# Gate convolutions on GpSimd, DeltaNet gates woven into attention, and a final norm applied while tokens are turned

### What is the reference?

```python
def trunk_layer(x, cond, lp, ctx):
    ...
    x = x + 0.5 * g1 * swiglu(h, lp['ffn1_w1'], lp['ffn1_w3'], lp['ffn1_w2'])
    h = rms_norm(x, lp['norm_mix']) * (1.0 + scm) + shm
    out, k_new, v_new, s_new = token_mix(h, lp, ctx)
    x = x + gm * out
    h = rms_norm(x, lp['norm_ffn2']) * (1.0 + sc2) + sh2
    x = x + 0.5 * g2 * swiglu(h, lp['ffn2_w1'], lp['ffn2_w3'], lp['ffn2_w2'])
def token_mix(h, lp, ctx):
    ...
    o_a = block_attention(...)                                   # softmax attention, 128-query blocks
    o_b = gate_b * depthwise_conv(gate_c * xb, lp['conv_b_w'])   # width 3
    o_c, s_end = gated_deltanet(...)                             # both directions
    o_d = fourier_mix(xd)
    out = jnp.concatenate([o_a, o_b, o_c, o_d], axis=-1) @ lp['w_out']
def gates(b_raw, a_raw, d):                                      # in gated_deltanet
    beta = jax.nn.sigmoid(b_raw.astype(f32))
    g = -decay_rate[d] * jax.nn.softplus(a_raw.astype(f32) + dtb[d])
y_prompt = rms_norm(yp, final_norm)
y_sample = rms_norm(ys, final_norm)
```

### What does the change do?

- The gated convolution of head group B goes from DVE to POOL, as seven steps on POOL for each of two channel chunks. Cached keys and values are loaded to other places, without waiting for the head norms.
- The gates' rows (exponentials, softplus) are computed by ACT and DVE during the head norms, their transposes stand after the first scores, their sums after the second pair's value products, their exponentials after the fourth pair's copies, and the rows of beta and decay in the last pair. Beta rows are formed from columns by a product with the identity.
- In attention, value products of a pair come after the next pair's scores, the next exponentials ahead of the copies of the turned probabilities, and the heads' output after the next maxima. Key transposes are interleaved with the DeltaNet's first broadcasts and Gram products.
- At the end, ACT multiplies the activations by the norm's gains, PE transposes the first half of the channels before the token sums are done, roots are taken per token (5 columns), and the inverse root is applied by DVE and ACT while they copy from PSUM.
- The first Fourier copy on ACT comes after the fourth convolution instead of the first.

```diff
+            def gate_conv(l, c):
+                def tap(j):
+                    v = V_CONVB + 2 * j + c
+                    return lcol[l][:, v:v + 1].to_broadcast([P, T])
+                x, y, z = PT[:, C_XB + c, :], PT[:, C_GC + c, :], PT[:, C_GB + c, :]
+                pool.tensor_tensor(x, x, y, ALU.mult)
+                pool.drain()
+                pool.tensor_tensor(y, x, tap(1), ALU.mult)
+                pool.tensor_tensor(gtmp, x, tap(0), ALU.mult)
...
+                i = pool.tensor_tensor(z, z, y, ALU.mult)
+                if c:
+                    i.then_inc(ob_ready.sem, 1)
...
-                pool.wait_ge(bc_used.sem, bc_used.at(l, 7))
-                settle(pool)
                 pool.dma_start(ckr.rearrange("p (h n) -> p h n", h=2),
...
+                for c in range(2):
+                    gate_conv(l, c)
...
                 scores(0)
+                pe.wait_ge(rows_ready.sem, rows_ready.at(l, 1))
...
                 for j in range(10):
                     if j < 9:
                         scores(j + 1)
+                    else:
+                        pe.wait_ge(gc_ready.sem, gc_ready.at(l, 1))
+                        beta_rows()
+                    if j:
+                        values(j - 1)
+                    if j == 2:
+                        gate_sums()
                     turn(j, 0)
+                    if j == 9:
+                        decay_rows()
                     turn(j, 1)
-                    values(j)
...
-                pe.wait_ge(gr_used.sem, gr_used.at(l, 1))
-                pe.wait_ge(gcol_ready.sem, gcol_ready.at(l, 1))
...
+                values(9)
+                pe.wait_ge(gr_used.sem, gr_used.at(l, 2))
...
-                for d in range(2):
-                    broadcasts(0, d)
-                for d in range(2):
-                    grams(0, d)
+                broadcasts(0, 0)
+                pe.wait_ge(pv_used.sem, pv_used.at(l, 10))
+                key_turns(0)
+                broadcasts(0, 1)
+                key_turns(1)
+                grams(0, 0)
+                key_turns(2)
+                grams(0, 1)
+                key_turns(3)
                 first_turn(0)
...
                 for j in range(10):
-                    turned(j)
                     if j < 9:
                         exps(j + 1)
+                    turned(j)
+                    if j == 3:
+                        act.wait_ge(gc_ready.sem, gc_ready.at(l, 1))
...
                 for j in range(10):
                     scale(j, 0)
-                    if j:
-                        heads_out(j - 1)
                     scale(j, 1)
                     if j < 9:
                         peaks(j + 1)
+                    if j:
+                        heads_out(j - 1)
+                    if j == 1:
+                        gate_columns()
...
-            for c in range(KC):
-                ve.scalar_tensor_tensor(xT[:, c, :], xT[:, c, :], fcol[:, c:c + 1], ssum, ALU.mult, ALU.mult).then_inc(fin_x, 1)
...
+            ve.wait_ge(rt_ready.sem, rt_ready.at(l, 7))
+            ve.reciprocal(tok_inv, tok_root)
...
+                ve.tensor_scalar(fin_row[:, t, 0:512], bank(fin_bank(t, 0)), tok_inv[:, t:t + 1], None, ALU.mult).then_inc(fin_e, 1)
```

More of the change, by code:

```diff
@@ L159, in build @@
         kall = ar("kall", A0 + 1280, T)
-        vtok = ar("vtok", A0 + 1920, 6 * 128).rearrange("p (t n) -> p t n", t=6)
+        vtok = ar("vtok", A0 + 5760, 6 * 128).rearrange("p (t n) -> p t n", t=6)
         pexp = [ar(f"pexp{b}", (A0 + 2688, U_CL)[b], 2 * T).rearrange("p (g t) -> p g t", g=2) for b in range(2)]
         pTs = [ar(f"pTs{g}", (A0 + 3968, U_CL + 2 * T)[g], T).rearrange("p (k n) -> p k n", k=5) for g in range(2)]
-        ckr = ar("ckr", A0 + 4864, 128)
+        ckr = ar("ckr", A0 + 6528, 128)
+        gtmp = at("gtmp", T, F32, made["hl"] + 4 * T * 4)[:]
         kct = ar("kct", A0 + 4992, 128)
@@ L204, in build @@
         gcr = PT[0:8, 8, :]
-        er = PT[0:8, 9, :]
+        er = PT[64:72, 9, :]
+        br = PT[64:72, 20, :]
+        sg = PT[0:8, C_XD, :]
+        sa = PT[32:40, C_XD, :]
         Sctx = PT[:, 2, 0:512].rearrange("p (d c n) -> p d c n", d=2, c=2)
@@ L217, in build @@
         gk = lambda i: gsm[:, 40 * i:40 * i + 40].rearrange("p (t e) -> p t e", t=NT)
-        G_BETA, G_G, G_GC, G_EG, G_BG, G_KD, G_EGL, G_T = range(8)
+        G_BETA, G_G, G_GC, G_EG, G_BG, G_KD, G_EGL, G_T, G_ALL = range(9)
         def tcol(c, n=128):
@@ L315, in build, with fin_bank @@
         fin_row = PTt[:, NT * D:2 * NT * D].rearrange("p (t n) -> p t n", t=NT)
+        xg = at("xg", KC * T, F32, made["hh"])[:].rearrange("p (c t) -> p c t", c=KC)
+        tok_root, tok_inv = gsm[:, 0:NT], gsm[:, 8:8 + NT]
+        def fin_bank(t, q):
+            return (5, 6, 0, 1, 2)[t] if q else t
         def raw_view(s, c, kind):
@@ L420, in _ @@
             sp.wait_ge(fin_e, 2)
+            sp.wait_ge(fin_x, KC + 1)
             sp.dma_start(outs[0][0], fin_row[:, 0, :]).then_inc(out_done, 16)
             for t in range(1, NT):
-                sp.wait_ge(fin_e, 2 * t + 2)
+                sp.wait_ge(fin_e, t + 2)
+                sp.wait_ge(fin_x, KC + t + 1)
                 sp.dma_start(outs[1][0, (t - 1) * P:t * P, :], fin_row[:, t, :]).then_inc(out_done, 16)
@@ L459, in vectors @@
                         pool.dma_start(lrow[l][v:v + 1, g * HEAD:(g + 1) * HEAD], a[name][l:l + 1]).then_inc(vec_in[l], 16)
+            def gate_conv(l, c):
[7 more added lines that the diff above has]
+                pool.tensor_tensor(gtmp, x, tap(0), ALU.mult)
+                pool.drain()
+                for _, lo, hi in STREAMS:
+                    pool.tensor_tensor(y[:, lo + 1:hi], y[:, lo + 1:hi], gtmp[:, lo:hi - 1], ALU.add)
+                pool.drain()
+                pool.tensor_tensor(gtmp, x, tap(2), ALU.mult)
+                pool.drain()
+                for _, lo, hi in STREAMS:
+                    pool.tensor_tensor(y[:, lo:hi - 1], y[:, lo:hi - 1], gtmp[:, lo + 1:hi], ALU.add)
+                pool.drain()
+                i = pool.tensor_tensor(z, z, y, ALU.mult)
+                if c:
+                    i.then_inc(ob_ready.sem, 1)
             def load_mod(l, n):
@@ L666, in feed_forward @@
                 down(NB_FF - 1)
-                square_sums(l, 1 if f == 0 else 3)
+                if f == 0 or l + 1 < DEPTH:
+                    square_sums(l, 1 if f == 0 else 3)
             pe.wait_ge(tables_in, 16)
@@ L816, in values, with gate_sums, beta_rows, decay_rows @@
                     mm.then_inc(pv_done.sem, 1)
-                scores(0)
+                def gate_sums():
+                    pe.wait_ge(gt_used.sem, gt_used.at(l, 1))
+                    for d in range(2):
+                        fp32(bank(4, 40).rearrange("p (t d h) -> p t d h", t=NT, d=2)[:, :, d, :], tri(d), gk(G_G)[:, :, 4 * d:4 * d + 4])
+                    fp32(bank(4, 40, 40), ones, gk(G_G)).then_inc(gc_done.sem, 1)
+                def beta_rows():
+                    pe.wait_ge(p_exp.sem, p_exp.at(l, 20))
+                    for t in range(NT):
+                        mm = fp32(tiles5(0)[64:72, t, :], gk(G_BETA)[:, t, :], ident)
+                    mm.then_inc(gr_done.sem, 1)
+                def decay_rows():
+                    for t in range(NT):
+                        pe.transpose(tiles5(2)[0:8, t, :], gk(G_GC)[:, t, :], ident)
+                        mm = fp32(tiles5(2)[64:72, t, :], gk(G_GC)[:, t, :], ident)
+                    mm.then_inc(gr_done.sem, 1)
+                def key_turns(k):
+                    if k >= 2:
+                        pe.wait_ge(kv_used.sem, kv_used.at(l, k - 1))
+                    for t in range(NT):
+                        mm = pe.transpose(tiles5((4, 6)[k % 2])[:, t, :], PT[:, (C_KC, C_KC + 1, C_VC, C_VC + 1)[k], t * P:(t + 1) * P], ident)
+                    mm.then_inc(kv_done.sem, 1)
+                scores(0)
+                pe.wait_ge(rows_ready.sem, rows_ready.at(l, 1))
+                for t in range(NT):
+                    pe.transpose(bank(1, 8, 384 + 8 * t), PS[0:8, t * P:(t + 1) * P], ident[0:8, 0:8])
+                for t in range(NT):
+                    mm = pe.transpose(bank(7, 8, 8 * t), PS[32:40, t * P:(t + 1) * P], ident[32:40, 32:40])
+                mm.then_inc(gt_done.sem, 1)
                 pe.wait_ge(f_lo.sem, f_lo.at(l, 2))
@@ L874, in broadcasts @@
                     for h in range(4):
-                        r = 4 * d + h
+                        r, c = 4 * d + h, h // 2
+                        sel = tb[64:72, T_BC + 128 * (2 * d + c):T_BC + 128 * (2 * d + c) + 128]
                         fp32(bank(z, P, P * h), ident[0:8, r:r + 1].to_broadcast([8, P]), gcr[:, cols])
[L877 to L880, removed]
+                        mm = fp32(bank(z + 1, 128, 256 * (h % 2) + 128 * c), sel, (er, br)[h % 2][:, cols])
                     mm.then_inc(e["bcast"].sem, 1)
@@ L985, in state_out @@
```

(115 more changed lines are left out.)

59 lines of the change are left out of this document (7 added, 52 removed).

### Where does the old version spend its time?

The page is one execution under the profiler, slowest core; times in us unless marked ns, Lnnn a source line. Parts: engine busy times, 40 slices in busy tenths (PEclk is TensorE's granted clock), DMA queues, the critical chain, the costliest instruction groups (busy, mean ns, idle before and its releaser), DMA issues.

```text
span 3232.3 us, 58312 instructions
## 1 busy us (share of the span) xinstructions
PE 3001.9 (93%) x24855; PEld 2827.9 (87%) x24855; DVE 1463.2 (45%) x2396; ACT 796.8 (25%) x1155; POOL 248.9 (8%) x297
## 2 busy tenths in 40 slices
PE   4999999898799989999989999989977988999997
PEld 3999999796488889999979999989946878999997
DVE  3434434514666444334354444443165755444444
ACT  2221211322412232221222212223233223221221
POOL 2000000100022100000010000010001211000001
PEclk6999999898888999999999999999987999999998
DMA  7254332211000133543421222222200002222111
GB/s 247 92 182 155 118 104 78 64 55 64 4 4 3 53 118 127 172 157 131 140 79 40 78 78 78 78 65 66 63 29 3 4 13 68 78 78 68 64 64 45
DMA packets 164006, 259.00 MB, mean 80 GB/s; under 512 B 12892, under 2 KB 131908, under 8 KB 163488
## 3 DMA queue, kind: packets, MB, share of 16 engines
q1 hardware_dynamic: 142112, 174.83, 16.7%
q0 software_dynamic: 21760, 82.20, 7.4%
HBM read 253.85 MB, written 3.15 MB: 80 GB/s over the span
## 4 chain that ended last, share of the span: by engine, by line
PE 65%; issue 24%; DVE 3%; ACT 3%; DMA 1%; POOLq 1%; DVEq 1%; POOL 0%; ACTq 0%
PE ps L562 48%; PE ps L549 15%; PE ps L585 2%; POOLq L447 1%; DMA PT<-mod_w 1%; ACT pexp L1217 1%; ACT pTs L1226 1%; PE ps L807 0%; DVE dTF L1692 0%; DVE PT L1341 0%; DVEq L1342 0%; DVE cv L1533 0%; DVEq L1620 0%; DVE xT L1761 0%; ACT uh L1049 0%
## 5 line engine op out<-in xcount | busy, mean ns | idle before, releaser
L562 PE MATMUL ps<-hh,uh 128*128 128x320 f32 x3744 | 864.6, 312 | 58.7 <-DVE hl L1368 48.6
L562 PE MATMUL ps<-hl,uh 128*128 128x320 f32 x3744 | 858.3, 311 | 0.0
L562 PE MATMUL ps<-hh,ul 128*128 128x320 f32 x3744 | 857.8, 310 | 0.0
L562 PEld LDWEIGHTS ps<-hh,uh 128*128 128x128 f32 x3744 | 629.7, 189 | 79.8 <-issue 68.4
L562 PEld LDWEIGHTS ps<-hl,uh 128*128 128x128 f32 x3744 | 631.5, 189 | 0.0
L562 PEld LDWEIGHTS ps<-hh,ul 128*128 128x128 f32 x3744 | 630.7, 189 | 0.0
L1333 DVE TENSOR_TENSOR ul<-raw,uh 128x1024 fp32r<-128x1024 f32 x322 | 390.5, 1234 | 336.9 <-ACT uh L1049 321.5
L1378 DVE SCALAR_TENSOR_TENSOR xT<-ps,modT,xT 128x128 f32<-128x128 f32 x736 | 371.5, 547 | 304.7 <-PE ps L562 303.6
L1049 ACT CAST uh<-raw 128x1024 fp32r<-128x1024 f32 x322 | 323.7, 1046 | 546.5 <-PE ps L562 420.6
L1398 DVE SCALAR_TENSOR_TENSOR PT<-ps,PT 128x640 f32<-128x640 f32 x88 | 72.6, 825 | 692.3 <-PE ps L562 692.3
L562 PE MATMUL ps<-gh,uh 128*128 (+1 forms) x1408 | 326.1, 313 | 15.2 <-DVE ul L1333 14.3
(11 more groups left out here) (236 smaller groups left out, 2372.6 us busy)
## 6 DMA issues: line engine op xcount, KB each, us to landing
raw<-ffn_w SPq DMA_DIRECT2D x264, 512.0 KB
PT<-mod_w POOLq DMA_DIRECT2D x72, 1024.0 KB, 8.9
raw<-w_in SPq DMA_DIRECT2D x40, 512.0 KB
raw<-w_out SPq DMA_DIRECT2D x8, 768.0 KB
ub<-mixer_tables POOLq DMA_DIRECT2D x2, 2176.0 KB, 8.6
out<-PT SPq DMA_DIRECT2D x5, 512.0 KB, 2.6
PT<-x_sample SPq DMA_DIRECT2D x4, 512.0 KB, 7.1
raw<-w_out SPq DMA_DIRECT2D x16, 128.0 KB
```

The lines of the kernel that those rows point to most:

```text
L562: last = pe.matmul(pair(q)[:, lo:hi], wt[:, wk * P:(wk + 1) * P], mv(mk, lo, hi), start=start and i == 0 and p_ == 0, stop=stop and i == n ...
```

### How fast was the old version?

| | before |
|---|---|
| time, median of 3 runs (lowest to highest) | 3227.48 us (3226.32 to 3233.99) |
| the profiled execution: its own time, span | 3234.0 us, 3232.3 us |
| busy share of the span: PE, DVE, ACT, POOL | 93%, 45%, 25%, 8% |
| mean granted PE clock | 0.951 |
| stretch 2400 to 2448 us (attention, second layer): PE, DVE, ACT busy | 34.73, 33.69, 26.17 us of 48 |
| stretch 2448 to 2467.3 us (gates, second layer): PE, DVE, ACT busy | 8.89, 9.53, 10.79 us of 19.3 |
| stretch 3207.5 to 3232.3 us (the end): PE, DVE, ACT busy | 10.19, 17.17, 1.70 us of 24.8 |

### What did the forecast say?

PE was taken to bound the long stretches, with waits hopping between engines in the two mixers and at the end. 2 x 20 + 12 = 52 us, some lost in new waits, gave 3178 us, range 3155 to 3204.

### What happened to the run time?

The edit saved 1.8% of the run time.

The changed kernel takes 3174.06 us (median of 4 runs, 3171.99 to 3176.77), the kernel before, run beside it again, 3230.73 us (3226.32 to 3236.16): a ratio of 0.9824, 95% interval 0.9805 to 0.9844, or about 57 us less. The profiled executions have spans of 3169.8 and 3232.3 us, 62.5 us apart, 6 us more than the medians.

The account below looks back on a forecast made before the run.

Parts of the forecast that it names:

- the sum: Whole kernel: 2 x 20 us from the layers plus 12 us at the end, 52 us, some lost in new waits.
- Gates: Last exponentials to broadcasts: 22.65 us fall to about 7, key turns give 4 back; estimate 12 us a layer.
- Attention's order: Attention pairs: 4.85 us instead of 5.04, the gain eaten by VectorE's wait for the gate columns; estimate nothing.
- Norms: Ahead of attention: convolutions on GpSimd and earlier loads take about 4.4 and 3.9 us away; estimate 8 us a layer.
- The rival named in the forecast: GpSimd's convolutions at half speed slow VectorE's, woven gate steps stall each attention pair, ending at 3240 us; slower given 0.04.
- The end: Last sums of squares to last eviction: 21 us fall to some 7, but the outputs' DMA crowds; estimate 12 us.
- the mixers: The two layers' stretches ahead of, in and after attention: 20 us forecast for each layer.

### Why was the prediction right, and which steps were not?

The forecast was 3178 us, the kernel took 3174.06; but the sum was right by luck, because two misses cancelled.

**The main cause of the outcome was not in the sum.** The largest piece is that the DeltaNet's broadcasts, small products that spread the rows of its gates over 128 partitions, alternate between partitions 0 to 7 and 64 to 71 and overlap on PE: 16 matmuls take 1.16 us instead of 2.05, and PE falls to its lower clock (1.2 GHz) less often in the chunks around them, three times instead of nine in the two layers. With this one part put back, the clock fell eight times there and the changed kernel took 3207.2 us, 33 of its 57 us lost: some 18 by the overlap (20 broadcasts of 0.89 us), some 10 by the granted clock, and some 5 where the clock fell in the 72 matmuls that close the last chunk; what decides that fall stayed open. The prediction had nothing for the DeltaNet's five chunks of tokens, which became 23.9 us shorter in the two layers (345.7 to 321.8), and expected the broadcasts to become longer, by 4 us a layer for the transposes of keys and values among them; that stretch became 4.9 us shorter. The step that failed is reading the diff by what it moves: a changed partition offset of two operands looks like bookkeeping. The trace of before did carry the price, 12.3 us of PE time for 96 such matmuls in three chunks.

**Gates: right in mechanism, off in size and incomplete.** Forecast: 22.65 us from the last exponentials to the broadcasts fall to about 7, less 4 for those transposes, 12 us a layer. Measured from the last pair's second exponential, 21.99 us fell to 9.90, 12.1 us a layer, but the attention loop ahead of them grew by 3.5 us a layer, as the gates' steps, and VectorE's waits for them, now stand in it. What the forecast lacked is the clock. Before, PE came out of the gates at a granted 0.50 and did the broadcasts' stretch in 15.9 us; after, at 1.00, in 10.8. Moving the gates back behind attention cost 12.4 us (3186.5 us), of which 9.2 us arose in the broadcasts at a granted 0.67. Both parts bear on that stretch: it gained 9.7 us in the two layers, and lost 8 when only the alternation was put back.

**Attention's order: right that it earns nothing, wrong by what it loses.** Forecast 4.85 us from one attention pair to the next instead of 5.04; measured 4.79. The gain was to be eaten by VectorE's wait for the gate columns. With the old order put back and the gates left woven in, the kernel took 3175.2 us, no difference that can be measured: 4.4 us saved in the loops, 3.1 us given back where the last value products come late.

**Norms: wrong, 16 us forecast, 3 us lost.** The step took 4.4 us of convolution and 3.9 us of load (3.75 in the trace) off the chain as if nothing ran beside them. Beside the load's wait PE was computing the second Fourier features, until 2387.63 against 2388.36, when it went on with what was loaded, so taking the wait away could give 0.7 us. Beside the reciprocal ahead of the convolution PE was still in the first Fourier products, until 2369.37 against 2366.95, so at most some 2 of the 4.4 us were there to be had. PE's timeline of the kernel before:

```profile
2361.79 7.58 PE L549 MATMUL ps<-ub,xcs 128*128 128x128 f32 x20
...
2383.67 3.96 PE L549 MATMUL ps<-ub,PT 128*128 128x256 f32 x10
2388.36 0.63 PE L779 MATMUL ps<-tb,PT 128*128 128x128 f32 x4 [0.73 <-DMA vtok<-cache_v]
```

And the price was missing: VectorE's convolutions, which head the stretch of the norms, became slower beside GpSimd (the short steps of one line 815 ns on average instead of 351), so that the first norm products started 17.6 us after the projection's last copy instead of 14.3. With the gate convolutions back on VectorE they started after 13.1 us, and these stretches were 2.9 us shorter each, although that kernel as a whole took 3180.6 us, because the granted clock fell elsewhere. The 24 us put on GpSimd's steps became 29.5. The chain of waits in the first layer of the kernel after shows one such step:

```profile
758.11 2.71 DVE cv L1593
760.82 0.66 DVEq L1594
```

The step that takes 0.35 us by itself ends at 760.82, just after GpSimd's first product (759.11 to 760.66 in the timeline; the step had begun 1.0 us ahead of that product, so the trace shows the shared end, not what held the step from its start). The Trainium skill, "SBUF — State Buffer", section Who interferes with whom, says that a VectorE instruction with two SBUF inputs contends with a GpSimd instruction that reads SBUF; the trace agrees, 2.71 us against 0.35. The rival named in the forecast, that GpSimd slows VectorE, was the right mechanism for this stretch, though not for the whole.

**The end: right.** Forecast 12 us; the stretch from the first product of token sums to the last instruction fell from 24.8 to 12.7 us. Roots for 5 columns instead of 640, half of the transposes ahead of the sums, and the scaling inside the eviction took the long steps off the chain; no run puts them back one by one. The outputs' transfers still end some 6 us after the last eviction starts.

So of 52 us forecast, 40 from the mixers and 12 from the end, the end came as said, the norms gave nothing, and the broadcasts that nobody had counted made up for them. Parts put back one at a time do not add up: the 33 us of the alternation and the 12.4 of the weaving each contain most of the same 9.7 us of the broadcasts' stretch. And the alternation alone in the kernel before gave only 16.5 us, as there the last 72 matmuls of both layers fell to half clock, 13 of the 17 us by which the chunks were longer in all than in the changed kernel.

### What carries over to other kernels?

Before pricing a wait that a change takes away, look at what the next engine was doing during it: the worth is the gap to the second-latest releaser, not the length of the wait. Read changed partition offsets of small matmul operands as a change of the matmuls' speed, and look at PE's timeline just after them for the clock. Measure a single part inside the full change as well as alone: the same code ran 6 us longer or shorter at one place as the granted clock fell there or not.

### What did the runs show of the hardware?

- Sixteen f32 matmuls with a contraction of 8 and 128 columns took 2.05 us on one set of rows and 1.16 us alternating between partitions 0 to 7 and 64 to 71, with one matmul at 277 and 283 ns.
- With the broadcasts on one set of rows, the granted clock fell to 0.50 (1.2 GHz) for some 3 to 4 us shortly after several of them; in the changed kernel's chunks, with two sets, three windows of 4 us show a fall: 0.64 from 888, 0.72 from 1012 and 0.57 from 2471.
- In the matmuls that close the DeltaNet's last chunk the clock either stayed at 1.00 or fell to 0.50 for some 20 us, the same 72 matmuls taking 8.1 or 14.53 us (13.45 where the clock rose earlier), in kernels that are alike there. What decides it stayed open.
- GpSimd's seven steps of a convolution took 29.5 us for two chunks (2315.41 to 2344.89) beside VectorE, against 24 expected, 5.5 us of it a wait after the first product.
